# The conditioning product with its two columns held stationary in four column tiles of the array

## What was changed

The roles in a block are exchanged. `csilu` is widened to 32 columns, of which the last 30 are zero, and becomes the stationary operand (128 x 32); the two weight tiles together, 256 columns, move. The eight contraction blocks go in turn to four column tiles of the array (`tile_position=(0, 32 * j)`, `j = kk % 4`), each with its own 32 partitions of the output, so that a block is 8 fp32 matmuls of 32x256 and leaves four partial sums as rows. VectorE copies them from PSUM to `modrows`. A second product (`turned`, two fp32 matmuls of 128x2) with a selector `sel` (a 128 x 2 array of zeros and ones) as moving operand adds the four partial sums and turns the rows into columns. This product stands one step later: behind the block of the next output tile, with the last one at the end of the phase (`tensor_end`). VectorE's addition of the bias (`keep`) moves with it. One more small DMA brings `sel` at the start, ahead of the input rows on SP. `mod_phase` keeps its form, with `csilu[:, kk, 0:2]`.

```diff
@@ -152,7 +152,7 @@
         res = lambda name, shape, dt=F32: ctx.enter_context(nc.sbuf_tensor(name, shape, dt))
         self.sq = res("square", [P, 4, P])
         self.cT = res("cT", [P, 16])
-        self.csilu = res("csilu", [P, KT, 2])
+        self.csilu, self.sel = res("csilu", [P, KT, 32]), res("sel", [P, 2])
         self.layers = [(res(f"cols{l}", [P, NCOL]), res(f"mod{l}", [P, 48, 2]), res(f"scale{l}", [P, 2, KT, 2]),
                         res(f"neglam{l}", [P, 1])) for l in range(DEPTH)]
...
@@ -186,6 +186,7 @@
         def _(sp):
             sp.dma_start(k.sq[:, :, :], k.dram["squares"].rearrange("p (a b) -> p a b", a=4)).then_inc(s_const.sem, 16)
             sp.dma_start(k.cT[:, :], k.dram["ccols"]).then_inc(s_const.sem, 16)
+            sp.dma_start(k.sel[:, :], k.dram["sel"]).then_inc(s_const.sem, 16)
             for b in range(TB):
                 if b >= 2:
                     sp.wait_ge(s_tr.sem, s_tr.at(b - 1))
...
@@ -194,7 +195,7 @@
         @block.tensor
         def _(pe):
-            pe.wait_ge(s_const.sem, s_const.at(32))
+            pe.wait_ge(s_const.sem, s_const.at(48))
             for b in range(TB):
                 pe.wait_ge(s_row[b % 2].sem, s_row[b % 2].at(16 * (b // 2 + 1)))
                 if b >= 2:
...
@@ -207,12 +208,13 @@
         @block.vector
         def _(dve):
             dve.memset(k.eps[:, :], EPS)
+            dve.memset(k.csilu[:, :, :], 0.0)
             for b in range(TB):
                 dve.wait_ge(s_tr.sem, s_tr.at(b + 1))
                 dve.tensor_copy(xT[:, :, b * P:(b + 1) * P],
                                 ps[:, (b % 2) * 1024:(b % 2 + 1) * 1024].rearrange("p (j t) -> p j t", j=KT)
                                 ).then_inc(s_ev.sem, 1)
-    s_const.base += 32
+    s_const.base += 48
     s_tr.base += TB
     s_ev.base += TB
     for s in s_row:
...
@@ -265,7 +267,7 @@
                 for j in range(G):
                     o = 2 * (g * G + j)
                     for kk in range(KT):
-                        last = pe.matmul(ps[:, o:o + 2], w[:, g, kk, j * P:(j + 1) * P], k.csilu[:, kk, :],
+                        last = pe.matmul(ps[:, o:o + 2], w[:, g, kk, j * P:(j + 1) * P], k.csilu[:, kk, 0:2],
                                          start=kk == 0, stop=kk == KT - 1)
                 last.then_inc(s_mm.sem, 1)
...
@@ -300,11 +302,12 @@
-    def __init__(self, k, l, j0, steps, w):
-        self.k, self.l, self.j0, self.steps, self.w = k, l, j0, steps, w
+    def __init__(self, k, l, j0, steps, w, rows):
+        self.k, self.l, self.j0, self.steps, self.w, self.rows = k, l, j0, steps, w, rows
+        self.s_rows, self.s_turn = k.tally("mod_rows"), k.tally("mod_turned")
         self.s_w = [k.tally("modw_pair0"), k.tally("modw_pair1")]
         self.s_mm, self.s_kept, self.s_scale = k.tally("mod_pair"), k.tally("mod_pair_kept"), k.tally("mod_kept")
-        self.banks = [k.psum[:, 1536:1540], k.psum[:, 3584:3588]]
+        self.banks = [k.psum[:, 1536:2048], k.psum[:, 3584:4096]]
     def has(self, pair):
...
@@ -323,33 +326,64 @@
             wm = self.k.dram["w_mod"][l].rearrange("(k p) n -> p k n", p=P)
             sp.dma_start(self.w[:, s, :, :], wm[:, :, bass.ds(tile * P, 2 * P)]).then_inc(self.s_w[s].sem, 16)
+    def turned(self, pe, pair, s):
+
+        pe.wait_ge(self.s_rows.sem, self.s_rows.at(pair * 2 + s + 1))
+        for j in range(2):
+            last = pe.matmul(self.banks[s][:, 256 + 2 * j:258 + 2 * j], self.rows[:, s, j * P:(j + 1) * P], self.k.sel[:, :],
+                             start=True, stop=True)
+        last.then_inc(self.s_turn.sem, 1)
+
     def tensor(self, pe, pair, s):
         if self.has(pair):
             pe.wait_ge(self.s_w[s].sem, self.s_w[s].at(pair * 16 + 16))
             if not is_first(pair):
                 pe.wait_ge(self.s_kept.sem, self.s_kept.at(pair * 2 + s - 1))
-            for j in range(2):
-                for kk in range(KT):
-                    last = pe.matmul(self.banks[s][:, 2 * j:2 * j + 2], self.w[:, s, kk, j * P:(j + 1) * P],
-                                     self.k.csilu[:, kk, :], start=kk == 0, stop=kk == KT - 1)
+            for kk in range(KT):
+                j = kk % 4
+                last = pe.matmul(self.banks[s][32 * j:32 * j + 32, 0:2 * P], self.k.csilu[:, kk, :], self.w[:, s, kk, :],
+                                 start=kk < 4, stop=kk >= 4, tile_position=(0, 32 * j))
             last.then_inc(self.s_mm.sem, 1)
+            if s == 1:
+                self.turned(pe, pair, 0)
+            elif not is_first(pair):
+                self.turned(pe, pair - 1, 1)
+
+    def tensor_end(self, pe):
+
+        self.turned(pe, self.steps // 2 - 1, 1)
+
+    def keep(self, dve, pair, s):
+
+        l, at = self.target(pair, s)
+        cols, mod = self.k.layers[l][0:2]
+        dve.wait_ge(self.s_turn.sem, self.s_turn.at(pair * 2 + s + 1))
+        dve.tensor_tensor(mod[:, bass.ds(at, 2), :], self.banks[s][:, 256:260].rearrange("p (j a) -> p j a", a=2),
+                          cols[:, bass.ds(at + COLS["bmod"], 2)].unsqueeze(2).to_broadcast([P, 2, 2]), ALU.add
+                          ).then_inc(self.s_kept.sem, 1)
     def vector(self, dve, pair, s):
         if self.has(pair):
-            l, at = self.target(pair, s)
-            cols, mod = self.k.layers[l][0:2]
             dve.wait_ge(self.s_mm.sem, self.s_mm.at(pair * 2 + s + 1))
-            dve.tensor_tensor(mod[:, bass.ds(at, 2), :], self.banks[s].rearrange("p (j a) -> p j a", a=2),
-                              cols[:, bass.ds(at + COLS["bmod"], 2)].unsqueeze(2).to_broadcast([P, 2, 2]), ALU.add
-                              ).then_inc(self.s_kept.sem, 1)
+            if not is_first(pair):
+                dve.wait_ge(self.s_turn.sem, self.s_turn.at(pair * 2 + s - 1))
+            dve.tensor_copy(self.rows[:, s, :], self.banks[s][:, 0:2 * P]).then_inc(self.s_rows.sem, 1)
+            if s == 1:
+                self.keep(dve, pair, 0)
+            elif not is_first(pair):
+                self.keep(dve, pair - 1, 1)
+
+    def vector_end(self, dve):
+
+        self.keep(dve, self.steps // 2 - 1, 1)
     def scales(self, dve, n):
         dve.wait_ge(self.s_kept.sem, self.s_kept.at(self.steps))
         norm_scales(dve, self.k, self.l, n, self.s_scale)
     def done(self):
-        self.s_mm.base += self.steps
-        self.s_kept.base += self.steps
+        for s in (self.s_mm, self.s_kept, self.s_rows, self.s_turn):
+            s.base += self.steps
         self.s_scale.base += 2
         for s in self.s_w:
             s.base += 8 * self.steps
...
@@ -483,7 +517,7 @@
     with ExitStack() as ctx:
         sb = lambda name, shape, dt=F32: ctx.enter_context(k.sbuf(name, shape, dt))
         wr, wh, wl = sb("wraw", [P, 2, KT, P]), sb("whi", [P, 2, KT, P], F32R), sb("wlo", [P, 2, KT, P], F32R)
-        adaln = Modulation(k, l + 1, 12, 2, sb("wmodpair", [P, 2, KT, 2 * P])) if l + 1 < DEPTH else None
+        adaln = Modulation(k, l + 1, 12, 2, sb("wmodpair", [P, 2, KT, 2 * P]), sb("modrows", [P, 2, 2 * P])) if l + 1 < DEPTH else None
         block = ctx.enter_context(nc.Block())
         acc = [ps[:, 0:W], ps[:, 2048:2048 + W]]
...
@@ -526,6 +560,7 @@
                 last.then_inc(s_ev.sem, 1)
             staggered(dve, KT, split, add)
             if adaln:
+                adaln.vector_end(dve)
                 adaln.scales(dve, 0)
         @block.tensor
...
```

More of the change, by code:

```diff
@@ L251, in _ @@
         def _(act):
-            act.activation(k.csilu[:, :, :], k.cT[:, :].rearrange("p (a k) -> p k a", a=2), ACT.Silu).then_inc(s_silu.sem, 1)
+            act.activation(k.csilu[:, :, 0:2], k.cT[:, :].rearrange("p (a k) -> p k a", a=2), ACT.Silu).then_inc(s_silu.sem, 1)
             act.wait_ge(s_lsum.sem, s_lsum.at(1))
@@ L544, in _ @@
             in_pairs(pe, KT, products)
+            if adaln:
+                adaln.tensor_end(pe)
     for s in (s_hi, s_lo, s_mm, s_ev):
@@ L580, in in_projection_phase @@
                     st[:, :, :].rearrange("p a t -> p (a t)")[:, 0:2048].rearrange("p (a t) -> p a t", a=4))
-        adaln = Modulation(k, l, 16, NIN if l + 1 < DEPTH else 16, sb("wmodpair", [P, 2, KT, 2 * P]))
+        adaln = Modulation(k, l, 16, NIN if l + 1 < DEPTH else 16, sb("wmodpair", [P, 2, KT, 2 * P]),
+                           sb("modrows", [P, 2, 2 * P]))
         block = ctx.enter_context(nc.Block())
@@ L2078 @@
         "hy_w1": A["hy_w1"], "hy_w2": A["hy_w2"], "hy_w3": A["hy_w3"], "hy_bias": A["hy_bias"].reshape(dep, 1, 512),
-        "squares": square_constants(), "rope": rope_constants(), "fwd": fwd, "inv": inv, "cfwd": cfwd, "cinv": cinv,
+        "squares": square_constants(), "sel": np.kron(np.ones((4, 1)), np.eye(32, 2)).astype(np.float32), "rope": rope_constants(), "fwd": fwd, "inv": inv, "cfwd": cfwd, "cinv": cinv,
         "z": z, "decay": decay,
```

## The program it belongs to

```python
m = (jax.nn.silu(c) @ w_mod[l] + b_mod[l])[:, None, :]          # c: (1, 1024), w_mod[l]: (1024, 6144)
sh1, sc1, g1, sh2, sc2, g2 = jnp.split(m, 6, axis=-1)
mc = jax.nn.silu(c_ctx) @ w_mod[l] + b_mod[l]
h = modulate(rmsnorm(xs, norm1_g[l]), sh1, sc1)
pa, pb, pc = jnp.split(h @ w_in[l], [IN_A, IN_A + IN_B], axis=-1)
...
new_xs = xs + g1 * mix
h2 = modulate(rmsnorm(new_xs, norm2_g[l]), sh2, sc2)
xs = new_xs + g2 * conv_ffn(h2, ffn_w_up[l], ffn_conv_w[l], ffn_conv_b[l], ffn_w_down[l])
```

## The kernel as it stood

| what | value |
|---|---|
| median of three timed runs | 4933.3 us |
| span of the profiled execution, first to last instruction | 4915.3 us |
| median less that span (what lies around it) | 18.0 us |
| TensorE matmuls, busy | 3974.9 us, 81% of the span |
| VectorE, busy | 2237.0 us, 46% |
| ACT, busy | 1142.1 us, 23% |
| mean granted TensorE clock | 0.881 of full |
| the 40 blocks (L333), busy | 159.7 us, 1280 records of 260 ns |

### Its profile

How to read it: one execution, slowest core, us unless ns; L and a number is a source line. 1 busy time by engine, 2 the same in 40 slices (tenths; PEclk the granted TensorE clock), 3 DMA queues, 4 the chain that set the end, 5 groups by cost and what they waited for, 6 DMA issues and landing times. The chain is left out here.

```text
span 4915.3 us, 48809 instructions
## 1 busy us (share of the span) xinstructions
PE 3974.9 (81%) x19082; PEld 3242.4 (66%) x19082; DVE 2237.0 (46%) x2941; ACT 1142.1 (23%) x1714; POOL 115.6 (2%) x140
## 2 busy tenths in 40 slices
PE   7898877652885879999999798767628857999998
PEld 6786654541774758888888586535527745888886
DVE  1304426243885145444544503444348833455555
ACT  1311110012554042221111411110125523222221
POOL 0000000100000000000000000100000000000000
PEclk9888866885996889999999898868869978999999
DMA  5331220104001201111110342121040030111111
GB/s 182 101 109 63 73 99 32 62 35 117 0 1 60 99 28 44 34 39 38 38 39 20 120 137 64 48 73 71 30 107 1 0 111 26 56 46 52 46 50 52
DMA packets 278520, 295.42 MB, mean 60 GB/s; under 512 B 9376, under 2 KB 247968, under 8 KB 276770
## 3 DMA queue, kind: packets, MB, share of 16 engines
q1 hardware_dynamic: 269924, 256.91, 16.5%
q0 software_dynamic: 8448, 36.44, 2.4%
HBM read 242.19 MB, written 51.12 MB: 60 GB/s over the span
## 5 line engine op out<-in xcount | busy, mean ns | idle before, releaser
L435 PE MATMUL banks<-gh,uhi 128*128 128x512 f32 (+1 forms) x1760 | 652.3, 371 | 41.9 <-DVE gl L407 41.9
L436 PE MATMUL banks<-gh,ulo 128*128 128x512 f32 (+1 forms) x1760 | 651.6, 370 | 0.0
L437 PE MATMUL banks<-gl,uhi 128*128 128x512 f32 (+1 forms) x1760 | 650.8, 370 | 0.0
L937 DVE SCALAR_TENSOR_TENSOR xT<-banks,mod,xT 128x512 f32<-128x512 f32 (+1 forms) x440 | 303.4, 698 | 705.6 <-PE banks L437 705.6
L435 PE MATMUL banks<-hh,whi 128*128 128x512 f32 (+1 forms) x944 | 388.9, 412 | 47.3 <-DVE hl L407 30.9
L435 PEld LDWEIGHTS banks<-gh,uhi 128*128 128x128 f32 x1760 | 334.3, 190 | 100.3 <-issue 33.8
L437 PEld LDWEIGHTS banks<-gl,uhi 128*128 128x128 f32 x1760 | 334.0, 190 | 56.2
L436 PEld LDWEIGHTS banks<-gh,ulo 128*128 128x128 f32 x1760 | 334.3, 190 | 55.6
L436 PE MATMUL banks<-hh,wlo 128*128 128x512 f32 (+1 forms) x944 | 366.0, 388 | 0.0
L437 PE MATMUL banks<-hl,whi 128*128 128x512 f32 (+1 forms) x944 | 363.5, 385 | 0.0
L435 PE MATMUL banks<-fhi,dhi 128*128 128x512 f32 (+1 forms) x880 | 330.5, 376 | 24.3 <-DVE dlo L929 15.8
(11 more groups left out here) (244 smaller groups left out, 6749.8 us busy)
## 6 DMA issues: line engine op xcount, KB each, us to landing
uraw<-in_ffn_w_up SPq DMA_DIRECT2D x88, 512.0 KB, 4.1
wmodpair<-in_w_mod SPq DMA_DIRECT2D x40, 1024.0 KB, 5.3
wraw<-in_w_in SPq DMA_DIRECT2D x44, 512.0 KB, 6.2
draw<-in_ffn_w_down SPq DMA_DIRECT2D x176, 128.0 KB, 3.9
p_mid<-stage POOLq DMA_DIRECT2D x30, 640.0 KB, 3.5
fw<-in_fwd SPq DMA_DIRECT2D x4, 2816.0 KB, 9.6
x_mid<-xT SPq DMA_DIRECT2D x2, 5120.0 KB, 20.2
kraw<-p_mid SPq DMA_DIRECT2D x32, 320.0 KB, 8.3
```

The source lines that it names most:

```text
L435: pe.matmul(out, wh, xh, start=first, stop=False)
L436: pe.matmul(out, wl, xh, start=False, stop=False)
L437: return pe.matmul(out, wh, xl, start=False, stop=last)
L937: dve.scalar_tensor_tensor(xT[:, o, t0:t0 + w], dacc[(o * NCH + c) % 2][:, 0:w], k.mod[:, 40 + o, a:a + 1], xT[:, o, t0:t0 + w], ALU.mult, ...
```

## On the chip

Change in run time: -3.2%.

| what | before | changed |
|---|---|---|
| median of four timed runs each | 4934.8 us | 4773.0 us (4770.7 to 4776.5) |
| ratio, 95% interval | | 0.9681 (0.9657 to 0.9704) |
| span of the profiled execution | 4915.3 us | 4769.1 us |
| TensorE matmuls, busy | 3974.9 us | 3824.5 us |
| mean granted clock | 0.881 | 0.884 |

The kernel is 162 us faster. I had forecast 85 us, with a range that ended at 4803: the direction was right and the size wrong by half. The two spans differ by 146.2 us.

The account below looks back on a forecast made before the run. Bound taken: block records at 109 ns and the clock falling behind blocks. Blocks -24 us, clock -62 and start +1 sum to -85, taking 4933.3 to 4848 us; range 4803 to 4922.

Parts of the forecast that it names:

- What bounds the kernel: In the blocks on TensorE: weight loads at 109 ns a record, 3.49 us a block, and a clock falling behind them.
- The streaming of the block: Eight matmuls on column tiles, 16 records of 217 ns overlapping partly in 9 turns: 1.95 us a block.
- Two changes of shape: Changing the stationary operand's shape on TensorE, twice a block at 0.25 us each: 0.5 us.
- The turning product's own 0.44 us: Two fp32 matmuls of two columns in each block, 4 records at 109 ns: 0.44 us.
- the full-overlap rival: All four column tiles stream at once, clock regained: 1.81 us a block, -128 us in all, 4805 us; chance 0.08.
- The clock: No clock fall behind a block any more, in plain tiles of both layers and layer 0's head tiles: -62 us.
- The sum behind a block: In layer 0's head tiles, the six-record sum after a block comes down to 2.2 us at full clock.
- VectorE: The 0.42 us copy out of PSUM and the later bias addition fall in idle time; nothing is added to the path.
- The start: One more DMA issue on SP ahead of the input rows, and its landing in tiny pieces: 1 us allowed.
- The offset of 18.0 us: Median time of the kernel before lies 18.0 us above its profiled span of 4915.3; kept unchanged in the forecast.
- The draining of each tile: Rival: each column tile change costs like a shape change, blocks of 5.46 to 6.51 us, 4972 us; chance 0.12.
- the clock that isn't regained: Rival: a quarter of the array working doesn't keep the clock up, only the blocks' 24 us come, 4910 us; chance 0.10.

Follow-up runs that it names:

- The fifth experiment: Kernel before with csilu 48 columns wide (46 zero), so each block matmul streams 48 columns, weights still stationary: 4863.4 us, ratio 0.9874.
- the first experiment: Changed kernel with csilu 128 columns wide (126 zero) and no column tiles, eight fp32 matmuls of 128x256 a block: 4859.0 us, ratio 0.9870.
- the second experiment: Changed kernel with all eight matmuls of a block on the same 32-column tile, one after another; VectorE copies 32 partitions: 4876.5 us, ratio 0.9903.

## Looking back

### Why the prediction was wrong in size

- **What bounds the kernel** was right: 109 ns a record, and a clock that falls behind the block. The fifth experiment keeps the length of the block and removes most of the falls; the first makes the block a little longer and removes them too.
- **The streaming of the block is the step that failed**: "the second of one can run beside the first of the next, 9 turns, 1.95 us". I had taken the sixteen records for one line in which a record that waits for its tile stops those behind it. The pace of 217 ns was right, for records of the same tile. But the four tiles run side by side whatever the order, so it is 4 records deep, 0.87 us. That is 1.08 us a block, 43 us in all. The price stood in the text as a rival, 0.08 likely, argued away with "the second record of a matmul needs the tile of the first": true, and no obstacle, since each tile has only four records to work off. The Trainium skill (TensorEngine Tiling (Array Packing), Key Properties) says that different tiles load and multiply in parallel; the trace agrees with 1.00 us for sixteen records. The Trainium skill's other rule (TensorE: Matmul & The Clock Gate, Part 3), by which a load overlaps matmuls only when the row group differs, doesn't hold for these column tiles: by it, as I read it, the block would have taken the 3.57 us of the second experiment.
- **Two changes of shape** were priced at 0.50 us from loads of 64 rows at half clock. The trace has 0.09 ahead of the block and 0.13 behind its last record, and 0.03 in the turning product: 0.25 us, another 10 us in all. The turning product's own 0.44 us was right within 0.07: in the first experiment, where no shape changes, it takes 0.37 us, so up to 0.10 of the 0.47 may be the change's. Together the block is 1.56 us, not 2.89, nor the 1.81 of the full-overlap rival. So the blocks gave 77.6 us where I had 24.
- **The clock**: forecast -62; the two input projections and the output projection show -64.2 in the trace, and the two experiments that leave the block about as long as it was give 60 (first) and 62 us (fifth). That it came within 2 us is in part luck. The plain tiles of layer 0 gave 22.4 us and not 25.6, since the first period is still 18.7 us (173.36 from 152.81 to 326.17, less ten of 15.47), by the wait for `hl` that I had overlooked; the heads of layer 0 gave 14.2 and not 17; the plain tiles of layer 1 gave 6.2 (169.51 less 141.96, less 11 x 1.94) and not 9.9, for its first period has the same wait; against that, the heads of layer 1, which I had counted at nothing, gave about 5 (118.25 us to the last block, now 105.56, less 4 x 1.94), and the output projection, which I had left out, 4.
- **The sum behind a block** came down as said: 2.40 us where the earlier trace rows have 4.61 and 4.09; from its start to the next projection matmul (386.13) it is 2.04 us, and 2.2 was forecast. The changed kernel's timeline in a head tile:

```profile
382.62 1.07 PE L344 MATMUL banks<-wmodpair,csilu 128*32 128x256 f32 x16
383.62 0.61 PE L333 MATMUL banks<-sel,modrows 128*128 128x2 f32 x4
...
384.09 2.40 PE L770 MATMUL banks<-headwork,square 128*128 128x512 f32 x6
...
...
387.89 8.15 DVE L730 RECIPROCAL headwork<-headwork 128x1280 f32<-128x1280 f32 x1 [10.59 <-ACT headwork L709]
```

- **VectorE** was right: the copy takes the 0.42 us forecast and is made in idle time (3.14 us ahead of it, and 10.59 us ahead of the reciprocal). The turning product stands right behind the block and nobody waits for it. "Nothing is added to the path" holds for what was added, but not for the split `hl`: two waits of 2.0 us came onto the path because the block ahead of them got shorter.
- **The start** was wrong in sign: the first block came 2.4 us earlier, not 1 later. The first phase's matmuls began 2.2 us earlier too (42.96 for 45.16); the selector's transfer has no visible price. I didn't try what moved it.
- **The offset of 18.0 us** between median and span wasn't something around the span, but the place of one fast execution among those of before. It should have been taken as an uncertainty of the base, not carried over: changed, it is 3.9 us. That is 14 of the 75 us by which 4848 misses 4773; the blocks are 54, the start 3, the clock 2 and the other small stretches of the table 2.

The draining of each tile and the clock that isn't regained are both refuted, by 1.00 us and by 1.00 of full clock.

### What to carry to other kernels

For a product with a few columns on one side, try those columns as the stationary operand, side by side in column tiles, and the big operand moving. Here the cost fell with the number of tiles (3.57, 1.87 and 1.00 us), and a second product with a selector put the result right. Price column tiles by the records of the deepest tile, not by the length of the list. Look for stretches in which TensorE is busy without a gap and the granted clock still falls behind them; they slow the work behind them (some 60 us here, beside 140 for the blocks themselves), and a cheap trial with zero columns shows that cost alone. And ask of a stretch that you shorten what it covered: here it was a split on VectorE.

### What the runs showed of the hardware

- Column tiles with 256 fp32 columns: 3.57, 1.87 and 1.00 us for sixteen records on one, two and four tiles; the order in which they are written changes it by 0.02 us. Records of one tile follow each other at 217 ns, those of different tiles start together.
- A matmul of fp32 with 128 x 128 stationary and 2 or 48 moving columns has the same pace, 109 ns a record, but the clock behind a block of them differs: 0.83 with 2, 0.98 with 48 in the plain tiles; with 16 it is 0.97 there, but in the head tiles 0.84 (0.85 with 2, 0.89 with 48, window 400 to 600), and the gain in time is less than half of that with 48.
- In the first phase TensorE is busy for 54.77 us with 128 fp32 matmuls of 128x2, 256 records, in both kernels, so 214 ns a record, twice the 109 ns of the same records in a block. The window from 60 to 80 of the changed kernel has a clock of 0.50, which fits: busy, with two columns a record, it stayed at the lower level all the time. The same window of the kernel before says 1.00, at the same pace:

```profile
60.00:80.00 20.00, 20.00 (x96) 20.00 (x95) 0.00 (x0) 0.00 (x0) 0.00 (x0) 1.00 0.01 2
```

By its pace it was at the lower level too, and the row is wrong there. The mean clock of 0.881 before then counts some 55 us at a level that they didn't have, and is nearer 0.875 (0.881 less 0.5 x 54.8 / 4915.3). Timed executions of the kernel before with spans of 4914 to 4918 us report 0.873 to 0.876 in all cases but one, which fits.
